# Each weight slab takes the place that comes free first, instead of a place by rotation

## The chip, the cores and the metric

The kernel runs on the 8 cores of one Trainium2 chip. All cores run the same program on their own 64 tokens and read the same weights; they do not exchange data. The metric is the device time in microseconds of the slowest core.

## The reference

One layer of a streaming encoder on 512 tokens of width 1024, float32 throughout. `h = RMSNorm(x)` goes through one input projection of 14,368 columns; three branches (a gated linear recurrence, a Mamba-2 scan and a cross-attention into 256 memory tokens) are gated, summed and projected; a SwiGLU block follows:

```
h = rmsnorm(x, norm_mix_pre[l]);  proj = h @ w_in[l]
y_hg  = hgrn2_mixer(hq, hf, hi, hog, ...)
y_ssm = mamba2_mixer(sz, sxbc, sdt, ...)
y_xa  = memory_cross_attention(xq, mem_n, w_mem_kv[l])
merged = gates[0]*(y_hg @ w_br_hg) + gates[1]*(y_ssm @ w_br_ssm) + gates[2]*(y_xa @ w_br_xa)
x = x + rmsnorm(merged @ w_out[l], norm_mix_post[l])
g, u = split(rmsnorm(x, norm_ffn_pre[l]) @ w_ffn_up[l])
x = x + rmsnorm((silu(g) * u) @ w_ffn_down[l], norm_ffn_post[l])
```

All the arithmetic that matters for time is matrix products with these weights. Each core needs every weight once.

## The kernel before

**The stream.** The weights are cut into 234 slabs of 128 x 1024 float32 (512 KB), numbered 0 to 233 in the order in which TensorE uses them. SyncE (SP) issues one DMA per slab, in that order (`load(n)`, L517; the DMA is L533). Nearly all of them are "direct" slabs, read by TensorE as the moving operand of products with 64 stationary columns (L704). The 32 slabs of the kinds `S` and `f` are split into a high part (ScalarE, L908) and a low part (GpSimd, L583) and used in products over all 512 tokens (L615).

**The order.** `STEPS` is one list, written by hand, that each engine walks for its own part. Steps that matter here: `("A","f",7)` uses the last split slab, number 135; `("X",half,k)` are eight products per half that read `xt` and `AT` (L628), with `("B","vi",0)` (slabs 140 to 143) after `X 0` and `("B","vi",1)` (slabs 144 to 147) after `X 1`; then come `brssm 3` (148 to 151), `brhg` (152 to 159), `out` (160 to 167), `up` 0 to 10 (168 to 211) and `down` (212 to 233).

**The places.** A slab lands in one of 41 places (`raw[SLOT[n]]`). Fifteen are there from the start. The others are lent by other tiles once these are dead: six after step `("sY",7)` (semaphore `ysm`), eight after slab 135, one after slab 139, three after `("hgC",3)` (`hg_ki`), one after `X 0 7`, one each after `X 1 1`, `X 1 3` and `X 1 5`, two after `X 1 7` (`ax`), and two after slab 147 (`FREED`, L211). Some must be given back before the `up` products (`LENT_UNTIL`).

**Which place a slab takes.** Before the change, the places rotate: `_free` is a list, a slab takes its first entry and puts it back at the end (L239 to L253). The new places of an entry of `FREED` are put in front of the list at a slab number that is worked out from the number of places so far (L232). SP then waits, before a load, for the slab that held the place last (`slab_used`, counted up by TensorE), or for the event that frees the new places, once for the whole group. Because SP issues in order, a load that waits holds all later ones.

Of the kernel before, what the change touches and what calls it, by code (L numbers as in the profile page):

```python
# [34 lines left out]
KT = D // P  # L35
TT = T // P
INNER = 2 * D
GROUPS = 8
# [23 lines left out]
COLS, _n = {}, 0  # L62
# [66 lines left out]
def slabs_of(kind, c):  # L129
    if kind == "brssm":  # L130
        return SSM_BATCH[c // 2][1] - SSM_BATCH[c // 2][0]
    if kind in PARTS:
        return PARTS[kind][c][2]
    return NSLAB_OF.get(kind, 4)
# [10 lines left out]
SLABS = []  # L145
# [19 lines left out]
NSLABS = len(SLABS)  # L165
# [24 lines left out]
SMALL, BANK_USE, _uses = {}, {}, {b: 0 for b in range(4, 8)}  # L190
# [7 lines left out]
HI_RING, RAW_RING = 2, 14  # L198


def slabs_before(step):
    at = STEPS.index(step)
    return sum(slabs_of(*s[1:]) for s in STEPS[:at] if s[0] in ("A", "B"))
# [8 lines left out]
FREED = [(OWN_DONE, None, (("W", 0),)),  # L212
         (None, ("sY", GROUPS - 1), (("G", 0), ("G", 4), ("G", 8), ("G", 12), ("AT", 8), ("FX", 0))),
         (LAST_F, None, tuple(("ACTS", a) for a in (0, 4, 8, 20, 24, 28)) + tuple(("HI", a) for a in (0, 4))),
         (None, ("hgC", XH - 1), (("KI", 8), ("KI", 12), ("Y", 16))),
         (None, ("X", 0, KT - 1), (("AT", 0),)),
         (None, ("X", 1, 1), (("V", 0),)),
         (None, ("X", 1, 3), (("V", 4),)),
         (None, ("X", 1, 5), (("V", 8),)),
         (None, ("X", 1, 7), (("V", 12), ("AT", 4))),  # L220
         (LAST_SLAB["vi", 1], None, (("KI", 0), ("KI", 4)))]


def freed_after(entry):
    return slabs_before(entry[1]) - 1 if entry[0] is None else entry[0]


FREED.sort(key=freed_after)
MORE_RAW, MORE_AT = [], []
for _slab, _step, _places in FREED:  # L230
    _first = freed_after((_slab, _step)) + RAW_RING + len(MORE_AT) + 1
    MORE_RAW.append((_first, len(_places), _slab, _step))  # L232
    MORE_AT += _places
RAW_SLOTS = RAW_RING + len(MORE_AT) + 1

TAIL_FIRST = {("G", 8): slabs_before(("B", "up", 0)), ("G", 0): slabs_before(("B", "up", 1)),
              ("G", 4): slabs_before(("B", "up", 1))}
LENT_UNTIL = {RAW_RING + _i: TAIL_FIRST[_place] for _i, _place in enumerate(MORE_AT) if _place in TAIL_FIRST}
SLOT, SLOT_BEFORE, SLOT_USE = [], [], []  # L239
_free, _last, _uses, _new = list(range(RAW_RING)) + [RAW_SLOTS - 1], {}, {}, RAW_RING  # L240
for _n in range(NSLABS):
    for _first, _count, _slab, _step in MORE_RAW:
        if _n == _first:
            _free = list(range(_new, _new + _count)) + _free
            _new += _count
    _free = [_s for _s in _free if _n < LENT_UNTIL.get(_s, NSLABS)]
    _s = _free.pop(0)
    _free.append(_s)
    SLOT.append(_s)
    SLOT_BEFORE.append(_last.get(_s))  # L250
    SLOT_USE.append(_uses.get(_s, 0))
    _last[_s], _uses[_s] = _n, _uses.get(_s, 0) + 1


SPLIT = [n for n in range(NSLABS) if SLABS[n][0] in ("f", "S")]
# [12 lines left out]
def layer(nc, x_in, x_own, pre_in, stream, wdt_in, cols_in, rows_in, valid_in, mem_in, memT_in, post_in, fpost_in, out):  # L268
    with ExitStack() as ctx:
# [143 lines left out]
        ysm, gate2, part = yg[0:OWN, :], yg[OWN:P, 0:D], yg[OWN:P, D:D + 512]  # L413
# [24 lines left out]
        for i, (region, off) in enumerate(MORE_AT + [("AT", 12)], RAW_RING):  # L438
            at = starts[region] + off
# [25 lines left out]
        def sem(name):  # L465
            if name not in sems:
                sems[name] = ctx.enter_context(nc.semaphore(name))
            return sems[name]
# [46 lines left out]
        @block.sync  # L515
        def _(sp):
            def load(n):  # L517
                if SLOT_BEFORE[n] is not None:

                    sp.wait_ge(sem("slab_used"), SLOT_BEFORE[n] + 1)  # L520
                for first, count, slab, step in MORE_RAW:
                    if n == first and slab is None:
                        if step[0] == "X":
                            sp.wait_ge(sem("ax"), KT * step[1] + step[2] + 1)
                        elif step[0] == "sY":
                            sp.wait_ge(sem("ysm"), GROUPS)
                        elif step[0] == "hgC":
                            sp.wait_ge(sem("hg_ki"), step[1] + 1)
                        else:
                            sp.wait_ge(sem("small"), SMALL[step] + 1)  # L530
                    elif n == first:
                        sp.wait_ge(sem("slab_used"), slab + 1)
                sp.dma_start(raw[SLOT[n]][:], stream[n]).then_inc(sem(f"raw_in{SLOT[n]}"), 16)  # L533

            for t in range(TT):
                sp.dma_start(h_tok[:, t, :], x_in[:, t, :]).then_inc(sem(f"x_in{t}"), 16)
                if t in (1, 2):
                    load(t - 1)
            for n in (FIRST_SLAB["S", 0], 2, 3):
                load(n)  # L540
            sp.dma_start(cols[:], cols_in).then_inc(sem("cols_in"), 16)
            sp.dma_start(wdt[:], wdt_in).then_inc(sem("wdt_in"), 16)
            sp.dma_start(rows[:], rows_in).then_inc(sem("rows_in"), 16)
            sp.dma_start(valid[:], valid_in).then_inc(sem("rows_in"), 16)
            for n in range(TT + 1, NSLABS):
                load(n)
            for half in range(2):
                sp.wait_ge(sem("o_ready"), half + 1)
                c = slice(512 * half, 512 * half + 512)
                sp.dma_start(out[:, c], o_row[:, c]).then_inc(sem("stored"), 16)  # L550
            sp.wait_ge(sem("stored"), 32)
# [1297 lines left out]
```

## Time and profile before

| | us |
|---|---|
| median of the 2 runs shown | 514.92 (503.97 and 525.88) |
| profiled execution, device time | 504.29 |
| its span on the slowest core (core 2) | 502.2 |
| spans of the 8 cores | 498.4 to 502.2 |
| TensorE busy | 484.9 (97% of the span) |
| mean DMA rate over the span | 260 GB/s |

The span goes from the first to the last instruction of a core. The device time is 2.1 us longer than the longest span. A page of the profile gives the busy time of each engine, the busy share and the DMA rate in 40 slices of 12.6 us, and the chain of work that ended last. The views used below are: the cores, the engines' waits, the instructions in order of time, the DMA issues of a stretch with their time to landing, and busy time by windows. SPq is SyncE's own queue, from which the DMAs of the slabs are issued.

### The profile page before, as it was taken

What the parts mean: (1) busy time and instruction counts of PE and PEld (TensorE: products, weight loads), DVE (VectorE), ACT (ScalarE), POOL (GpSimd) and SP (SyncE); (2) the same over time, 40 slices, a digit from 0 to 9 for tenths busy, and PEclk for the clock granted to TensorE, in tenths of its full rate; (3) what the DMA queues carried; (4) which work ended last, traced back from release to release, by engine and by line L of the source; (5) the groups of instructions that cost most, each with busy time, mean ns of one, the idle gap of its engine ahead of it and who ended that gap; (6) DMA issues with size and microseconds to landing.
All of it is one profiled execution on the core that took longest, in us unless ns stands there. A gap on an engine that the chain in (4) does not pass through costs nothing.

```text
span 502.2 us, 7000 instructions; the slowest of 8 cores (498.4 to 502.2 us)
## 1 busy us (share of the span) xinstructions
PE 484.9 (97%) x2560; PEld 304.9 (61%) x2560; DVE 265.7 (53%) x500; ACT 217.0 (43%) x374; POOL 80.5 (16%) x53
## 2 busy tenths in 40 slices
PE   6899999999999999999999999999999999999983
PEld 4486656666766586687765655666778853433331
DVE  2775588456655542964447637487651035533321
ACT  3723566224433725772222336854844323433311
POOL 2031132311321111131211212203000000000000
PEclk9999999999999999999999999999999999999999
DMA  8999778775568756434879987999799889999991
GB/s 240 311 337 326 224 227 253 233 250 178 209 181 276 221 204 193 133 136 140 253 235 318 318 312 222 307 340 343 273 298 337 282 247 339 339 336 324 327 334 60
DMA packets 39730, 130.78 MB, mean 260 GB/s; under 512 B 4305, under 2 KB 8657, under 8 KB 39442
## 3 DMA queue, kind: packets, MB, share of 16 engines
q1 hardware_dynamic: 35008, 125.36, 77.3%
q10 hardware_dynamic: 4690, 4.99, 3.5%
q8 instruction: 21, 0.34, 0.3%
q14 instruction: 11, 0.09, 0.1%
HBM read 130.07 MB, written 0.26 MB: 260 GB/s over the span
## 4 chain that ended last, share of the span: by engine, by line
PE 88%; DMA 7%; DVE 1%; ACT 1%; SPq 1%; issue 1%; DVEq 0%; ACTq 0%
PE bank L615 36%; PE bank L704 33%; DMA raw<-in_stream 7%; PE bank L628 4%; PE bank L712 2%; PE bank L817 2%; PE bank L838 2%; PE bank L828 1%; PE bank L872 1%; PE bank L855 1%; PE bank L831 1%; PE bank L840 1%; PE bank L778 1%; PE bank L682 1%; DVE G L1521 0%
## 5 line engine op out<-in xcount | busy, mean ns | idle before, releaser
L583 POOL TENSOR_TENSOR w_lo<-raw,w_hi 128x1024 fp32r<-128x1024 f32 x31 | 77.6, 2503 | 264.6 <-ACT w_hi L908 264.6
L615 PE MATMUL bank<-h_hi,w_hi 128*128 128x512 f32 (+1 forms) x264 | 105.2, 399 | 0.0
L615 PE MATMUL bank<-h_lo,w_hi 128*128 128x512 f32 (+1 forms) x264 | 101.5, 385 | 0.0
L615 PE MATMUL bank<-h_hi,w_lo 128*128 128x512 f32 (+1 forms) x264 | 101.5, 384 | 0.0
L974 ACT ACTIVATE btmp<-bank 64x512 f32<-64x512 f32 (+1 forms) x52 | 29.9, 583 | 122.9 <-PE bank L704 122.3
L704 PE MATMUL bank<-raw,own_st 128*64 128x512 f32 (+1 forms) x288 | 73.1, 599 | 1.5 <-DMA raw<-in_stream 1.1
L615 PEld LDWEIGHTS bank<-h_hi,w_hi 128*128 128x128 f32 x264 | 49.6, 188 | 24.9 <-issue 14.7
L1294 DVE SCALAR_TENSOR_TENSOR cv<-xpad,cols,cv 128x512 f32<-128x512 f32 x72 | 56.2, 780 | 2.5
L615 PEld LDWEIGHTS bank<-h_hi,w_lo 128*128 128x128 f32 x264 | 49.6, 188 | 10.1
L615 PEld LDWEIGHTS bank<-h_lo,w_hi 128*128 128x128 f32 x264 | 49.7, 188 | 9.4 <-issue 0.5
L1292 DVE TENSOR_SCALAR cv<-xpad,cols 128x512 f32<-128x512 f32 x24 | 15.1, 629 | 74.5 <-ACT xpad L941 69.2
L915 ACT ACT_TABLE_LOAD x32 | 41.1, 1283 | 18.5 <-DVE dte L1538 4.2
L704 PEld LDWEIGHTS bank<-raw,own_st 128*64 128x64 f32 (+1 forms) x288 | 21.9, 139 | 38.8 <-issue 36.6
L941 ACT ACTIVATE xpad<-bank 128x512 f32<-128x512 f32 x24 | 14.3, 595 | 58.2 <-PE bank L615 58.1
L704 PE MATMUL bank<-raw,h_st 128*64 128x512 f32 x160 | 35.4, 595 | 0.0
L908 ACT ACTIVATE w_hi<-raw 128x1024 fp32r<-128x1024 f32 x32 | 33.7, 1052 | 0.2
L628 PE MATMUL bank<-AT,xt 128*128 128x256 f32 x128 | 28.9, 383 | 0.6 <-ACT sxt L966 0.6
L628 PEld LDWEIGHTS bank<-AT,xt 128*128 128x128 f32 x128 | 23.9, 190 | 5.4 <-ACT sxt L966 1.4
L704 PE MATMUL bank<-raw,act_st 128*64 128x256 f32 (+1 forms) x132 | 21.1, 457 | 3.2 <-DMA raw<-in_stream 3.1
L704 PEld LDWEIGHTS bank<-raw,h_st 128*64 128x64 f32 x160 | 11.7, 137 | 20.3 <-issue 20.0
L1307 DVE TENSOR_TENSOR a_up<-bank,btmp 64x512 f32<-64x512 f32 x12 | 8.2, 682 | 23.0 <-ACT btmp L974 22.8
L704 PEld LDWEIGHTS bank<-raw,act_st 128*64 128x64 f32 x132 | 8.7, 136 | 14.2 <-DMA raw<-in_stream 6.4
(268 smaller groups left out, 565.6 us busy)
## 6 DMA issues: line engine op xcount, KB each, us to landing
raw<-in_stream SPq DMA_DIRECT2D x234, 512.0 KB, 10.6
h_tok<-in_x SPq DMA_DIRECT2D x4, 512.0 KB, 7.8
xt<-in_x ACTq DMA_DIRECT2D x4, 512.0 KB, 14.8
memT<-in_memT ACTq DMA_DIRECT2D x1, 1024.0 KB, 10.1
mem<-in_mem ACTq DMA_DIRECT2D x1, 1024.0 KB, 9.5
q_tok<-in_x_own ACTq DMA_DIRECT2D x1, 256.0 KB, 8.6
zg<-in_post ACTq DMA_DIRECT2D x1, 256.0 KB, 9.9
zg<-in_fpost ACTq DMA_DIRECT2D x1, 256.0 KB, 8.9
```

What stands on the lines that cost most here:

```text
L583: g.tensor_tensor(w_lo[SLOT[n]][:], raw[SLOT[n]][:], w_hi[ORDER[n] % HI_RING][:].bitcast(F32), ALU.subtract).then_inc(sem("lo_pool"), 1)
L615: last = mm(bank[use % 2][:, c], l[:, w], rr[:, k, c], start=k == 0 and j == 0, stop=k == KT - 1 and j == 2)
L628: last = mm(bank[use % 2][:, 0:4 * OWN], xt[:, k, t, :], AT[:, half, t].rearrange("p h t -> p (h t)"), start=t == 0, stop=t == TT - 1)
L704: last = mm(bank[2 + unit % 2][at, o0:o0 + width], st, raw[SLOT[n]][:, c0:c0 + width], start=first, stop=final)
L712: last = nc.tensor.transpose(bank[b][:, i * m:(i + 1) * m], tok[:, c0 + i * P:c0 + (i + 1) * P], ident[rowsl, rowsl])
L817: last = mm(bank[a][:, t * P + q * OWN:t * P + q * OWN + OWN], KI[:, b, q, t * P:(t + 1) * P], QT, start=True, stop=True)
L908: f(w_hi[ORDER[n] % HI_RING][:], raw[SLOT[n]][:], ACT.Copy).then_inc(sem("hi_ready"), 1)
L915: act.preload_act_table_set(name)
L941: ins = f(xpad[s % 2][:, 0:T], b[:], ACT.Copy)
L974: f(btmp[u % 2][dst, 0:w], bank[2 + u % 2][src, 0:w], ACT.Copy).then_inc(sem("b_tmp"), 1)
L1292: ch.step(TS(dst, x[:, 0:T], col("conv", 3 * CONVT + ct), col("cb", ct), ALU.mult, ALU.add))
L1294: last = STT(dst, x[:, d:d + T], col("conv", (3 - d) * CONVT + ct), dst, ALU.mult, ALU.add)
```

## The change

The rotation and the list of new places at fixed slab numbers are gone. Every place now carries a key: the position in `STEPS` at which it becomes free. A place that has held a slab gets the key of the step and sub-step that uses this slab (`use_key`), a lent place gets the key of the step that frees it. Each slab takes the place with the smallest key. The first use of a lent place carries a wait of its own for the event that frees it (`FIRST_WAIT`), so that a wait no longer covers a group of loads.

```
-MORE_RAW, MORE_AT = [], []
+def use_key(n):
+    kind, c, j = SLABS[n]
+    return STEPS.index(("A" if kind in ("f", "S") else "B", kind, c)), j
+
+MORE_AT, FREE_KEY, FREE_BY = [], {}, {}
 for _slab, _step, _places in FREED:
-    _first = freed_after((_slab, _step)) + RAW_RING + len(MORE_AT) + 1
-    MORE_RAW.append((_first, len(_places), _slab, _step))
-    MORE_AT += _places
+    for _place in _places:
+        _at = RAW_RING + len(MORE_AT)
+        FREE_KEY[_at], FREE_BY[_at] = use_key(_slab) if _step is None else (STEPS.index(_step), 9), (_slab, _step)
+        MORE_AT.append(_place)
...
 for _n in range(NSLABS):
-    for _first, _count, _slab, _step in MORE_RAW:
-        if _n == _first:
-            _free = list(range(_new, _new + _count)) + _free
-            _new += _count
-    _free = [_s for _s in _free if _n < LENT_UNTIL.get(_s, NSLABS)]
-    _s = _free.pop(0)
-    _free.append(_s)
+    _s = min((_at for _at in _free if _n < LENT_UNTIL.get(_at, NSLABS)), key=lambda at: _free[at])
+    assert _free[_s] < use_key(_n)
+    if _s not in _last and _s in FREE_BY:
+        FIRST_WAIT[_n] = FREE_BY[_s]
...
-                for first, count, slab, step in MORE_RAW:
-                    if n == first and slab is None:
...
-                    elif n == first:
+                if n in FIRST_WAIT:
+                    slab, step = FIRST_WAIT[n]
+                    if step is None:
                         sp.wait_ge(sem("slab_used"), slab + 1)
+                    elif step[0] == "X":
+                        sp.wait_ge(sem("ax"), KT * step[1] + step[2] + 1)
+                    elif step[0] == "sY":
+                        sp.wait_ge(sem("ysm"), GROUPS)
+                    else:
+                        sp.wait_ge(sem("hg_ki"), step[1] + 1)
                 sp.dma_start(raw[SLOT[n]][:], stream[n]).then_inc(sem(f"raw_in{SLOT[n]}"), 16)
```

Nothing else is changed: slabs, their order, and the instructions of the computing engines are the same; only the addresses of some places differ. Two places of SP's queue show what moves.

**SP around slab 124.** The first row is slab 123's load in both; `ysm` is counted up by the last VectorE operation of `sY 7`, and `slab_used` here is the use of slab 109. Before:

```order
L533 DMA raw3_88<-in_stream 128x1024 [waits slab_used]
L533 DMA raw14_180<-in_stream 128x1024 [waits ysm]
L533 DMA raw15_182<-in_stream 128x1024
L533 DMA raw16_184<-in_stream 128x1024
L533 DMA raw17_186<-in_stream 128x1024
```

With the change:

```order
L532 DMA raw3_88<-in_stream 128x1024 [waits slab_used]
L532 DMA raw4_89<-in_stream 128x1024 [waits slab_used]
L532 DMA raw15_182<-in_stream 128x1024 [waits ysm]
L532 DMA raw16_184<-in_stream 128x1024 [waits ysm]
L532 DMA raw17_186<-in_stream 128x1024 [waits ysm]
```

Slab 124 takes the place of slab 109 and no longer waits for `ysm`; slabs 125 to 129 take the same lent places as before, one of the six is left for slab 130.

**SP from slab 176 to slab 187.** `ax` counts the products `X`: the four waits on it stand for `X 1 1`, `X 1 3`, `X 1 5` and `X 1 7`. Before:

```order
L533 DMA raw1_86<-in_stream 128x1024 [waits slab_used]
L533 DMA raw33_218<-in_stream 128x1024 [waits ax]
L533 DMA raw34_220<-in_stream 128x1024 [waits ax]
L533 DMA raw35_222<-in_stream 128x1024 [waits ax]
L533 DMA raw36_224<-in_stream 128x1024 [waits ax]
L533 DMA raw37_226<-in_stream 128x1024
L533 DMA raw2_87<-in_stream 128x1024 [waits slab_used]
L533 DMA raw3_88<-in_stream 128x1024 [waits slab_used]
L533 DMA raw17_186<-in_stream 128x1024 [waits slab_used]
L533 DMA raw18_188<-in_stream 128x1024 [waits slab_used]
L533 DMA raw38_228<-in_stream 128x1024 [waits slab_used]
```

With the change:

```order
L532 DMA raw1_86<-in_stream 128x1024 [waits slab_used]
L532 DMA raw2_87<-in_stream 128x1024 [waits slab_used]
L532 DMA raw33_218<-in_stream 128x1024 [waits ax]
L532 DMA raw34_220<-in_stream 128x1024 [waits ax]
L532 DMA raw35_222<-in_stream 128x1024 [waits ax]
L532 DMA raw36_224<-in_stream 128x1024 [waits ax]
L532 DMA raw37_226<-in_stream 128x1024 [waits ax]
L532 DMA raw3_88<-in_stream 128x1024 [waits slab_used]
L532 DMA raw4_89<-in_stream 128x1024 [waits slab_used]
L532 DMA raw38_228<-in_stream 128x1024 [waits slab_used]
L532 DMA raw39_230<-in_stream 128x1024 [waits slab_used]
```

Slab 177 takes the place of slab 143 (use of it ends `vi 0`) ahead of the four waits on `ax`, and each of slabs 178 to 180 waits for the event for which its predecessor in the stream waited. From slab 188 on, every slab waits for the use of the same slab as before. Slab 169 goes likewise ahead of `hg_ki`, and slab 172 takes the last place freed by it.

## Rows read from the trace of the kernel before

**Rows 1.** The cores and the two dies: spans and granted clock.

```profile
core 2: 502.2 us, clock 0.998
...
die 0 (median of its cores): 500.1 us, clock 0.997
die 1 (median of its cores): 499.8 us, clock 0.996
```

**Rows 2.** The page, parts 1 and 2: engines, then 40 slices of the span.

```profile
PE 484.9 (97%) x2560; PEld 304.9 (61%) x2560; DVE 265.7 (53%) x500; ACT 217.0 (43%) x374; POOL 80.5 (16%) x53
...
DMA  8999778775568756434879987999799889999991
```

**Rows 3.** Chain of work that ended last, 470 to 502 us: start, length, what.

```profile
473.95 20.40 DMA raw<-in_stream
...
494.39 1.11 PE bank L704 x8
```

**Rows 4.** TensorE's waits, 405 to 500 us: total, times, longest.

```profile
PE bank L704 <- DMA raw<-in_stream: 3.1, 6, 1.6
```

**Rows 5.** TensorE in order of time, 478 to 496 us: start, length, idle before.

```profile
478.44 7.40 PE L704 MATMUL bank<-raw,act_st 128*64 128x512 f32 x52
486.56 1.08 PE L704 MATMUL bank<-raw,act_st 128*64 128x256 f32 x8 [0.73 <-DMA raw<-in_stream]
...
490.65 1.08 PE L704 MATMUL bank<-raw,act_st 128*64 128x256 f32 x8 [1.59 <-DMA raw<-in_stream]
...
493.15 1.08 PE L704 MATMUL bank<-raw,act_st 128*64 128x256 f32 x8 [0.16 <-DMA raw<-in_stream]
494.39 1.08 PE L704 MATMUL bank<-raw,act_st 128*64 128x256 f32 x8 [0.15 <-DMA raw<-in_stream]
```

**Rows 6.** Windows: PE, PEld, DVE, ACT, POOL busy, PEclk, DMA share, GB/s.

```profile
358.00:360.00 2.00, 2.00 (x16) 1.54 (x14) 0.53 (x3) 1.97 (x4) 0.00 (x0) 1.00 0.09 35
...
403.00:404.00 1.00, 1.00 (x24) 1.00 (x21) 0.00 (x0) 0.00 (x0) 0.00 (x0) 1.00 0.00 0
...
407.00:490.00 83.00, 80.47 (x426) 30.33 (x422) 33.98 (x74) 26.00 (x62) 0.00 (x0) 1.00 1.00 332
```

**Rows 7.** SP's waits, 280 to 500 us.

```profile
SPq L533 <- PE bank L628: 23.2, 5, 9.2
...
SPq L533 <- DVE yg L1675: 9.7, 1, 9.7
SPq L533 <- DVE KI L1528: 4.0, 1, 4.0
```

**Rows 8.** SP's issues in order of time, from narrow stretches.

```profile
302.64 0.33 SPq L533 DMA_DIRECT2D raw<-in_stream  x1
...
398.04 0.33 SPq L533 DMA_DIRECT2D raw<-in_stream  x1
...
401.49 0.33 SPq L533 DMA_DIRECT2D raw<-in_stream  x1
...
290.06 2.90 SPq L533 DMA_DIRECT2D raw<-in_stream  x4
```

**Rows 9.** Slab DMAs issued 414 to 474, then 401 to 401.8: median us to landing.

```profile
raw<-in_stream SPq DMA_DIRECT2D x40, 512.0 KB, 19.0
...
raw<-in_stream SPq DMA_DIRECT2D x1, 512.0 KB, 6.5
...
L533 SPq DMA_DIRECT2D raw<-in_stream x40: 487/1295/4121, 414.1 to 473.9; - x40
```

**Rows 10.** TensorE's waits, 280 to 470 us.

```profile
PE bank L628 <- ACT sxt L966: 0.6, 2, 0.4
```

**Rows 11.** TensorE in order of time, 383 to 412 us.

```profile
402.07 3.71 PE L704 MATMUL bank<-raw,sxt 128*64 128x128 f32 x64 [0.22 <-issue]
```

**Rows 12.** Window 405 to 480 us on core 3 and on core 2.

```profile
405.00:480.00 75.00, 74.53 (x374) 27.08 (x372) 32.05 (x68) 24.51 (x57) 0.00 (x0) 1.00 1.00 320
405.00:480.00 75.00, 74.54 (x385) 27.66 (x382) 32.06 (x68) 24.50 (x57) 0.00 (x0) 1.00 1.00 330
```

More of the change, by code:

```diff
@@ L221 @@
          (LAST_SLAB["vi", 1], None, (("KI", 0), ("KI", 4)))]
-def freed_after(entry):
-    return slabs_before(entry[1]) - 1 if entry[0] is None else entry[0]
-FREED.sort(key=freed_after)
-MORE_RAW, MORE_AT = [], []
+def use_key(n):
+    kind, c, j = SLABS[n]
+    return STEPS.index(("A" if kind in ("f", "S") else "B", kind, c)), j
+MORE_AT, FREE_KEY, FREE_BY = [], {}, {}
 for _slab, _step, _places in FREED:
-    _first = freed_after((_slab, _step)) + RAW_RING + len(MORE_AT) + 1
-    MORE_RAW.append((_first, len(_places), _slab, _step))
-    MORE_AT += _places
+    for _place in _places:
+        _at = RAW_RING + len(MORE_AT)
+        FREE_KEY[_at], FREE_BY[_at] = use_key(_slab) if _step is None else (STEPS.index(_step), 9), (_slab, _step)
+        MORE_AT.append(_place)
 RAW_SLOTS = RAW_RING + len(MORE_AT) + 1
@@ L238 @@
 LENT_UNTIL = {RAW_RING + _i: TAIL_FIRST[_place] for _i, _place in enumerate(MORE_AT) if _place in TAIL_FIRST}
-SLOT, SLOT_BEFORE, SLOT_USE = [], [], []
-_free, _last, _uses, _new = list(range(RAW_RING)) + [RAW_SLOTS - 1], {}, {}, RAW_RING
+SLOT, SLOT_BEFORE, SLOT_USE, FIRST_WAIT = [], [], [], {}
+_free = dict(FREE_KEY)
+_free.update({_at: (-1, _at) for _at in list(range(RAW_RING)) + [RAW_SLOTS - 1]})
+_last = {}
 for _n in range(NSLABS):
-    for _first, _count, _slab, _step in MORE_RAW:
-        if _n == _first:
-            _free = list(range(_new, _new + _count)) + _free
-            _new += _count
-    _free = [_s for _s in _free if _n < LENT_UNTIL.get(_s, NSLABS)]
-    _s = _free.pop(0)
-    _free.append(_s)
+    _s = min((_at for _at in _free if _n < LENT_UNTIL.get(_at, NSLABS)), key=lambda at: _free[at])
+    assert _free[_s] < use_key(_n)
+    if _s not in _last and _s in FREE_BY:
+        FIRST_WAIT[_n] = FREE_BY[_s]
     SLOT.append(_s)
     SLOT_BEFORE.append(_last.get(_s))
-    SLOT_USE.append(_uses.get(_s, 0))
-    _last[_s], _uses[_s] = _n, _uses.get(_s, 0) + 1
+    SLOT_USE.append(SLOT.count(_s) - 1)
+    _last[_s], _free[_s] = _n, use_key(_n)
 SPLIT = [n for n in range(NSLABS) if SLABS[n][0] in ("f", "S")]
@@ L520, in load @@
                     sp.wait_ge(sem("slab_used"), SLOT_BEFORE[n] + 1)
-                for first, count, slab, step in MORE_RAW:
-                    if n == first and slab is None:
[L523 to L530, printed above, removed]
-                    elif n == first:
-                        sp.wait_ge(sem("slab_used"), slab + 1)
+                if n in FIRST_WAIT:
+                    slab, step = FIRST_WAIT[n]
+                    if step is None:
+                        sp.wait_ge(sem("slab_used"), slab + 1)
+                    elif step[0] == "X":
[4 more added lines that the diff above has]
+                        sp.wait_ge(sem("hg_ki"), step[1] + 1)
                 sp.dma_start(raw[SLOT[n]][:], stream[n]).then_inc(sem(f"raw_in{SLOT[n]}"), 16)
```

## The prediction, made before the changed kernel had run

> **What bounds the kernel now.** I look at the cores first: core 2 is the slowest, both dies run at the same clock and within 0.3 us of each other [rows 1], so the execution is undisturbed and core 2 can stand for all. The page then says that TensorE is busy for 97% of the span [rows 2]. Taken alone, that would close the case: a change of SP's waits can give nothing. But the row of DMA shares under it is at 9 in each of the six slices before the last, and the chain ends in a transfer: the last slab is issued at 473.95 and lands 20.40 us later, TensorE's last products start 0.04 us after it [rows 3]. So I ask where TensorE idles in the last 95 us. It is 3.1 us in six waits, all for slabs [rows 4], and all before the last six slabs: work is unbroken from 478.44 for 7.40 us, to 485.8, and then each slab takes 1.08 us of products and a wait [rows 5]. **Two bounds meet at the end**: TensorE could be done 3.1 us sooner, and the stream of slabs is what holds it.
>
> When does that stream start to be unbroken? In the windows, the DMA engines stand still around 359 and around 403; from 407 to 490 their share is 1.00 at 332 GB/s [rows 6]. The last pause ends with the load issued at 401.49 [rows 8]. That is slab 180, the one that waits for `X 1 7`: TensorE's product chain `X` ends and `vi 1` starts at 402.07 [rows 11]. From there 54 slabs (180 to 233) follow each other without a gap. In this stretch SP's own waiting costs nothing: its issues take 1.3 us in the median where an issue elsewhere takes 0.33, and a slab lands 19.0 us after its issue, some 12 slabs of 1.6 us deep [rows 9]. The view of waits puts SP's idle time there down to TensorE, but the queue is full all the time.
>
> **The change, part by part.** What the change can give is therefore one number: how many slabs are already through when the last pause ends.
>
> *Slab 124 and its neighbours.* SP waited 9.7 us for `ysm`, until 302.64 [rows 7, 8]. Now slab 124 goes out when slab 109 has been used, which must lie within those 9.7 us, and the slabs up to 155 can land up to one slab time earlier. On the path this is worth **0**: TensorE waits for no slab between 280 and 470 us; the longest for another engine's result is of the size of the 0.6 us shown, for ScalarE [rows 10]. And the head start does not last: slabs 156 to 163 wait for the use of slab 135 in both kernels, the DMA engines drain to a share of 0.09 there [rows 6], and behind this pause both streams are at the same slab.
>
> *Slab 169 and slab 172.* The wait for `hg_ki` (4.0 us) now holds slab 170 instead of 169, and slab 172 is issued with that group instead of after `X 0 7` (most of the 9.2 us wait) [rows 7]. The DMA engines are at 9 tenths in those slices [rows 2], so there is a backlog and the landings stay as they are. **0** by itself.
>
> *Slabs 177 to 181.* These are issued one event earlier: 177 at the end of `vi 0`, 178, 179 and 180 after `X 1 1`, `X 1 3` and `X 1 5`. So slab 180 goes out at 398.04 instead of 401.49 [rows 8] and moves while the DMA engines were idle before; at 401.49 the restart begins with slab 181. From there **53 slabs instead of 54** stand behind the last pause. The pause itself stays, as two places cannot be had before `X 1 7`.
>
> *Slabs 184 to 187.* Before, 184 waited for the use of slab 148 (the first of `brssm 3`, which starts at 402.07 + 3.71 = 405.8). Now it waits for slab 145, half way through `vi 1`, at 402.07 + 3.71/2 = 403.9 [rows 11], 185 and 186 for slab 147, at 405.8, 187 for slab 149 as before. At 404 three slabs (181 to 183) are queued, 4.8 us of transfer, which lasts until 409, so none of these issues is late in either kernel. **0**.
>
> *The waits themselves.* SP has 16 more loads with a wait. A load with a wait costs 0.86 us of SP's time (four issues, the last of 0.33, in 2.90 us [rows 8]: 2.57/3), of which at most 0.86 - 0.33 = 0.53 is the wait. A slab needs 1.6 us on the DMA engines, so even a row of such loads is issued faster than it lands. **0**; if that cover were gone, the eight loads after the pause at 359 would pay 8 x 0.53 = 4.2 us, far from the end and ahead of another pause.
>
> *One slab in the final stretch.* 524,288 bytes at 332 GB/s are 1.58 us [rows 6]; at 320 GB/s, as on core 3, 1.64 [rows 12]. From the landings: slab 180 lands 6.5 us after 401.49 [rows 8, 9], at 408.0, the last at 494.35, so 53 slabs take 86.4 us, 1.63 each. The last ones follow each other at 1.25 us (490.65, 493.15 two later, [rows 5]), the fastest pace in these rows. So one slab less is worth between 1.25 and 1.64 us; I take **1.6**, since the slab that drops out shortens the full stretch and not its last slabs, and it is between 1.58 and 1.63. The Trainium skill (HBM Reference, Specifications) gives an effective 358 GB/s per core when both cores of a pair stream. By that a slab would be 1.46 us and the gain 1.5 us. The measured rate lies below this share, and it decides.
>
> It is covered by TensorE's reserve: 3.1 us of waits at the end against 1.6, so the DMA engines stay the bound and the whole slab comes through. The sum: 504.29 - 1.6 = **502.7 us**, with a span of 500.6 on core 2. Bounds: nothing at all (504.3) and the whole of TensorE's waits (504.29 - 3.1 = 501.2). The profiled execution stands by the lower of the two runs shown (503.97); their median of 514.92 lies 10.6 us above it and the other run 21.6, so I forecast against the profiled time, not the median.
>
> **Rivals.**
> 1. *The forecast*, 502.7.
> 2. *TensorE is the bound after all*, 504.3. By this the waits in the last six slabs are only the depth of the stream and come back whatever is issued earlier, for example because slab 180, issued at 398.04, still stands behind other slabs and leaves no pause filled. Against it: the engines show a share of 0.00 at 403 [rows 6], room for more than one slab. The same time results if the new order does not do what it says.
> 3. *More than one slab*, 501.2. With 184 to 187 queued sooner too, the slabs behind the pause could flow at a better rate than now and TensorE loses no time at all. Against: the queue is some 12 slabs deep all along [rows 9], and more depth does not raise a rate.
> 4. *Slower through the shared memory*, 506.4. All eight cores run the same program, and with the change all have one more transfer open between 398 and 404, so that they enter the last stretch closer together. The rate there is shared: 320 to 330 GB/s by core [rows 12], while the last slabs of a core, with others done, go at 1.25 us each [rows 5]. If the mean slab time rises by 0.03 us, from 1.63 to 1.66, the gain is eaten over 53 slabs (53 x 0.03 = 1.6); that is the point from which this decides. At 1.70 it costs 53 x 0.07 = 3.7, less 1.6, so +2.1. A loss of over 2% needs 1.63 + (10.1 + 1.6)/53 = 1.85. For it: the cores differ by 3% in rate already. Against: both of these cores have streamed at a share of 1.00 from 405 on in the kernel before, so there is little left to bring closer together.
>
> **How the numbers follow.** Forecast 0.66, rival 2 0.14, rival 3 0.07, rival 4 0.13. A change of under 2% is no change that a measurement of this kernel can be held to tell; all of the forecast, of rivals 2 and 3 and most of rival 4 lie inside. Faster by over 2% would need 10 us, more than TensorE idles at the end: 0.02. Slower by over 2% is the far end of rival 4 and what neither row nor rule shows: 0.04. Same: 0.94. The range goes from rival 3 less some 1.7 us for the difference between executions (499.5) to rival 4 and somewhat beyond, 508, since the two runs shown say that the upper side is the open one.
>
> **What would show it.** After the change: the load of slab 124 before 302 and SP's long wait for `yg` behind it; a load of slab 180 near 398; DMA engines still at a share near 0 around 403; TensorE's waits for slabs at the end down from 3.1 to about 1.5 us; the last landing near 492.7; the products in between unchanged. If TensorE's waits at the end are still 3.1 us, rival 2 or 4 holds, and the rate from 407 to 490 tells which: 332 GB/s or below 326. If they are under 0.5, rival 3. A wait of TensorE for a slab before 480 us would show that I have read the order of places wrongly.

## The result, and the profile after

The changed kernel takes 503.08 us in the median of 34 runs, the kernel before 504.32 in the median of 33. The ratio is 0.9976 with a 95% interval from 0.9965 to 0.9986: 1.2 us faster, between 0.7 and 1.8. That is no change by the bound of 2%, but it is a real one, somewhat smaller than one slab. In some executions, whatever the kernel, some cores run at a lower granted clock and the time is 522 us or more: the two medians count them, while the ratio and the times below leave them out (the medians are then 502.78 and 504.04), and mean spans are over the dies whose four cores ran at full clock. Where only one to three times are left, their number is given, and a mean span of the cores stands beside them, its standard error in parentheses.

The profiled execution took 501.35 us, less than any of the 34 runs, so its span (499.3 against 502.2) is not to be compared by itself. The stretches inside it can be. The page of the changed kernel, parts 1 and 2, shows the same 97% and the same last third as [rows 2]:

```profile
PE 484.6 (97%) x2560; PEld 305.1 (61%) x2560; DVE 267.6 (54%) x500; ACT 217.1 (43%) x374; POOL 80.4 (16%) x53
...
DMA  7999778775659765444779998999699989999993
```

SP's waits on core 0, 280 to 500 us (total, times, longest), answer to [rows 7]. The wait for `yg` (semaphore `ysm`) is down from 9.7 to 4.0 us, since slab 124 no longer waits for it:

```profile
SPq L532 <- PE bank L627: 22.4, 5, 9.3
...
SPq L532 <- DVE KI L1527: 4.2, 1, 4.2
SPq L532 <- DVE yg L1674: 4.0, 1, 4.0
```

SP's issues in order of time, from narrow stretches of core 0, answer to [rows 8]. Slab 124 goes out at 298.14 and slab 180 at 397.89; the load at 401.35, when `X 1 7` is done, is now slab 181:

```profile
298.14 0.33 SPq L532 DMA_DIRECT2D raw<-in_stream  x1
...
397.89 0.33 SPq L532 DMA_DIRECT2D raw<-in_stream  x1
...
401.35 0.33 SPq L532 DMA_DIRECT2D raw<-in_stream  x1
```

The windows of core 0 (PE, PEld, DVE, ACT, POOL busy, PEclk, DMA share, GB/s) answer to [rows 6]: the DMA engines now work through 400 to 401, on slabs 179 and 180, the pause at 402 is still there, and the rate behind it is what it was on the other cores:

```profile
358.00:360.00 2.00, 2.00 (x16) 1.51 (x15) 0.58 (x2) 1.97 (x4) 0.00 (x0) 1.00 0.00 0
...
400.00:401.00 1.00, 1.00 (x7) 0.81 (x5) 0.00 (x0) 0.10 (x1) 0.00 (x0) 1.00 0.79 320
...
402.00:403.00 1.00, 1.00 (x20) 1.00 (x22) 0.17 (x1) 0.00 (x0) 0.00 (x0) 1.00 0.00 0
...
407.00:490.00 83.00, 81.60 (x440) 31.52 (x436) 33.84 (x74) 26.01 (x62) 0.00 (x0) 1.00 1.00 324
```

TensorE in order of time at the end of core 0 answers to [rows 5]. Unbroken work now reaches to 487.98 and two waits are left, 1.3 us in all:

```profile
478.28 9.70 PE L703 MATMUL bank<-raw,act_st 128*64 128x512 f32 x76
488.30 1.08 PE L703 MATMUL bank<-raw,act_st 128*64 128x256 f32 x8 [0.32 <-DMA raw<-in_stream]
490.38 2.17 PE L703 MATMUL bank<-raw,act_st 128*64 128x256 f32 x16 [1.00 <-DMA raw<-in_stream]
```

And TensorE's waits, 405 to 500 us, on core 0 and then on core 2, the core of [rows 4]:

```profile
PE bank L703 <- DMA raw<-in_stream: 1.3, 2, 1.0
...
PE bank L703 <- DMA raw<-in_stream: 1.6, 4, 0.7
```

Over all eight cores the median of this sum falls from 2.1 to 1.3 us.

### The profile page after: what moved, and what is told of

It is laid out like the page before. It is cut to its first block, busy times and chain, and to the rows that moved or that the text cites. A ratio compares the mean times of both kernels' runs of the same rounds, so it can differ in the third digit from the quotient of the medians.

```text
span 499.3 us, 7000 instructions; the slowest of 8 cores (498.1 to 499.3 us)
## 1 busy us (share of the span) xinstructions
PE 484.6 (97%) x2560; PEld 305.1 (61%) x2560; DVE 267.6 (54%) x500; ACT 217.1 (43%) x374; POOL 80.4 (16%) x53
## 4 chain that ended last, share of the span: by engine, by line
PE 88%; DMA 7%; DVE 1%; ACT 1%; SPq 1%; issue 1%; DVEq 0%; ACTq 0%
PE bank L614 36%; PE bank L703 33%; DMA raw<-in_stream 7%; PE bank L627 4%; PE bank L711 2%; PE bank L816 2%; PE bank L837 2%; PE bank L827 1%; PE bank L871 1%; PE bank L854 1%; PE bank L830 1%; PE bank L839 1%; PE bank L777 1%; PE bank L681 1%; SPq L535 0%
## 5 line engine op out<-in xcount | busy, mean ns | idle before, releaser
L1293 DVE SCALAR_TENSOR_TENSOR cv<-xpad,cols,cv 128x512 f32<-128x512 f32 x72 | 58.1, 808 | 2.5
L703 PEld LDWEIGHTS bank<-raw,own_st 128*64 128x64 f32 (+1 forms) x288 | 21.9, 139 | 37.9 <-issue 36.2
L923 ACT ACTIVATE cv<-cv 128x512 f32<-128x512 f32 x24 | 14.9, 623 | 6.1 <-DVE cv L1293 6.0
```

Source lines behind the costliest of these rows:

```text
L703: last = mm(bank[2 + unit % 2][at, o0:o0 + width], st, raw[SLOT[n]][:, c0:c0 + width], start=first, stop=final)
L923: return f(dst, src, ACT.Silu, **scaled)
L1293: last = STT(dst, x[:, d:d + T], col("conv", (3 - d) * CONVT + ct), dst, ALU.mult, ALU.add)
```

## The experiments

Two theories are kept apart throughout. **The stream**: the end is set by the number of slabs behind the last pause of the DMA engines, at one fixed price each, with TensorE a little behind as the next bound. **TensorE or the queue's depth**: the waits at the end have another cause, or the gain came from the earlier queue as a whole. The runs were made on three chips: the three hold kernels and cut4 on one, brssm_first, tail_only, head_only and four_waits on a second, the others on a third. Each chip also ran the kernel before, and none of the three the changed kernel itself. All kernels are edits of the changed kernel. The edits that hold a load back add waits ahead of it:

```
+                for name, value in {180: (("ax", 16),)}.get(n, ()):
+                    sp.wait_ge(sem(name), value)
                 sp.dma_start(raw[SLOT[n]][:], stream[n]).then_inc(sem(f"raw_in{SLOT[n]}"), 16)
```

### How many slabs stand behind the pause

`ax` 16 is `X 1 7`. Slab 180 alone:

> The changed kernel, but the load of slab 180 waits for X 1 7 again; slabs 177 to 179 keep their earlier issue. Theory (the end is set by how many slabs stand behind the last pause of the DMA engines, 1.6 us each): 54 slabs again, so the whole gain is gone, 1.2 to 1.6 us slower than the changed kernel and within 0.3 us of the kernel before; TensorE's waits for slabs at the end back near 3 us. Rival (the gain came from the deeper queue as a whole, 177 to 179 and 184 to 187 included): most of it stays, near 503.1. Rival (TensorE is the bound): all three kernels the same.

Measured 505.58 and 506.84 us beside one run of the kernel before at 505.08.

The same edit with `177` instead of `180`:

> The changed kernel, but slab 177 already waits for X 1 7, and with it all behind it. Theory: 57 slabs stand behind the pause instead of 53, 4 x 1.63 = 6.5 us slower than the changed kernel, less nothing: 5 to 6.5 us above 503.1, so about 509; TensorE's waits at the end near 8 us. Rival (TensorE is the bound and the waits are only the depth of the stream): under 1 us slower.

Measured 509.72 us (one run).

And with `173`:

> The changed kernel, but slab 173 already waits for X 1 7, so 61 slabs stand behind the pause instead of 53. Theory: 8 x 1.63 = 13 us slower than the changed kernel, about 516, on one line with the kernel that holds from slab 177. If the memory that the cores share can make up for it with a better rate (rival 4 turned round), the slope is below 1.5 us for a slab.

Measured 518.04 us (one run).

Few runs, but the traces say more than the times, since each of the 234 slabs has an issue and a landing. I take as the restart the issue of the first slab that `X 1 7` releases, and average over the eight cores. The last column is the mean span, over five to seven executions on the chip of the hold kernels:

| kernel | slabs behind the pause | 20th landing after the restart | 53rd landing | last landing | mean span |
|---|---|---|---|---|---|
| changed | 53 | 37.9 us | 90.2 us | 90.2 us | not run there |
| before | 54 | 37.8 | 90.3 | 91.6 | 501.9 (0.3) |
| hold180 | 54 | 38.0 | 90.8 | 92.0 | 501.4 (0.3) |
| hold177_180 | 57 | 37.7 | 90.7 | 96.7 | 506.4 (0.2) |
| hold173_180 | 61 | 38.6 | 91.3 | 103.7 | 512.5 (0.1) |

The n-th slab behind the pause lands at about the same time, whatever kernel it is and whichever slab it is: within 1.1 us at the 53rd. The last landing moves by (103.7 - 92.0)/7 = 1.67 us for a slab among the three that ran on one chip, and their mean span by (512.5 - 501.4)/7 = 1.6; the forecast had 1.63. The kernel hold180 differs from the kernel before by the addresses of places and by the earlier issue of slabs 124, 169, 172, 177 to 179, 184 and 185. It is 0.5 us below it by the mean spans, with an error of 0.4, and not below it by its times, so neither the addresses nor those issues make the gain, or not the most of it. What this does to TensorE is its waits for slabs, 405 us to the end, on the slowest core of hold180, hold177_180 and hold173_180:

```profile
PE bank L705 <- DMA raw<-in_stream: 4.0, 9, 1.1
...
PE bank L705 <- DMA raw<-in_stream: 7.0, 13, 1.3
...
PE bank L705 <- DMA raw<-in_stream: 12.7, 26, 1.7
```

In hold173_180 the DMA engines stand still from 390 to 402 (share, then GB/s, at the end of the row), and from 407 on they run at 319 GB/s on this core, within the 317 to 332 of all cores of the kernels before and changed. A longer pause is not made up for:

```profile
390.00:395.00 5.00, 4.81 (x22) 3.91 (x21) 1.13 (x4) 1.82 (x5) 0.00 (x0) 1.00 0.00 0
395.00:400.00 5.00, 5.00 (x25) 4.40 (x24) 0.00 (x0) 1.42 (x3) 0.00 (x0) 1.00 0.00 0
...
407.00:490.00 83.00, 75.36 (x364) 24.99 (x360) 31.41 (x67) 23.92 (x56) 0.00 (x0) 1.00 1.00 319
```

### Where the gain stops

Here the slabs stay and their bytes go:

```
+                cut = slice(0, 128) if 200 <= n < 204 else slice(0, SLAB)
-                sp.dma_start(raw[SLOT[n]][:], stream[n])...
+                sp.dma_start(raw[SLOT[n]][:, cut], stream[n][:, cut])...
```

> The changed kernel, but slabs 200 to 203 transfer only 128 of their 1024 columns each, so part of the weights of two up products is left out; products and waits are all there. The stream behind the pause is shorter by 3.5 slabs, 5.6 us of transfer. Theory (two bounds, TensorE in reserve by its 1.3 to 1.6 us of waits): TensorE's waits for slabs go to 0 and the gain stops there, 1.3 to 1.6 us faster than the changed kernel, about 501.6. Rival (the stream alone sets the end): 5.6 us faster, about 497.5.

> The changed kernel, but slabs 200 to 207 transfer 128 of their 1024 columns, so a part of the weights of two up products is left out. The stream is 7 slabs shorter, 11.4 us. Theory: the gain stops where TensorE is the bound, as with four cut slabs: 89.2 us from the restart to TensorE's last product, 2.2 us faster than the changed kernel, about 501, and no waits for slabs. Rival (the stream alone): 11 us faster.

Measured 500.07 us (one run) for four, and 499.97 and 500.75 for eight. Seven slabs less are not better than three and a half. TensorE in order of time at the end of core 0 of the kernel with eight cut slabs has no wait left, and its spans, of which the first and the last core have the shortest and the longest, lie close together:

```profile
477.42 12.29 PE L704 MATMUL bank<-raw,act_st 128*64 128x512 f32 x100
```

```profile
core 0: 496.5 us, clock 0.997
...
core 7: 497.9 us, clock 0.998
```

From the restart to TensorE's last product it takes 89.2 us in both, on every core, within 0.1. The mean of the changed kernel is 91.4 and that of the kernel before 92.8. So in these two traces TensorE had 3.6 us in reserve before and has 2.2 left. On the chips of the cut kernels the reserve before was larger: their mean span is 497.0 (0.1) in both, 4.9 us below that of the kernel before there (501.9, 0.3). The expectations of these two runs priced the floor at 501.6 and 501, and the runs lie 0.3 to 1.5 us lower. One part of this can be seen, as the metric is the slowest core. In 14 executions of the kernel before, the slowest core ended 2.1 us behind the mean of the eight, in three of the cut kernels 1.1.

The small dose was to lie between:

> The changed kernel, but slab 200 transfers 128 of its 1024 columns, so a part of the weights of one up product is left out. The stream is 7/8 of a slab shorter. Theory: 7/8 x 1.63 = 1.4 us faster than the changed kernel, since TensorE has 2.2 us in reserve there; last landing 88.8 us after the restart.

There is no time to set beside the others, but there is a mean span, 498.6 us (0.1, four executions). On the same chip the kernel before is at 501.9 (0.3), the kernel late177_179 below, which also has 53 slabs behind the pause, at 500.5 (0.3, three executions), and cut8 at 497.0 (0.1). So the small dose does lie between, 1.9 us (0.4) below 53 whole slabs where 1.4 was forecast. The last landing does not resolve it. On cores 0, 1, 4 and 5 of the profile it is 90.4 us after the restart, where 88.8 was expected; late177_179 has 91.4 and the changed kernel, on another chip, 90.2.

### Which part of the change gives it

The two halves of the change, each alone. Slab 124 back behind `ysm`:

> The changed kernel, but the load of slab 124 waits for ysm again: only the part of the change behind slab 168 is left. Theory: all the gain is there, the same time as the changed kernel (503.1), 0.2 to 0.3% below the kernel before. Rival (the earlier stretch has a share): nearer to 504.3.

And slabs 169 to 185 back behind their old events, only slab 124 early:

> The changed kernel, but slabs 169, 172, 177 to 180, 184 and 185 wait for the events for which they waited before: only the part at slab 124 is left. Theory: the same time as the kernel before, within 0.1%; last landing 91.6 to 92 us after the load of slab 180.

On one chip, with 14 undisturbed runs of the kernel before: the tail part alone is at 0.9972 (0.9956 to 0.9989), the head part alone at 1.000 (0.998 to 1.002). The whole gain is the tail part's. The mean spans are 500.2 (0.1) and 501.8 (0.2), beside 501.5 (0.1) for the kernel before: 1.6 us between the two halves. The last landing after the restart agrees: 91.1 and 92.9 us. Both kernels have the new addresses.

Within the tail part, slabs 177 to 179 were put back and only slab 180 left early (with slab 179, at `X 1 5`):

> The changed kernel, but slabs 177 to 179 wait for X 1 1, X 1 3 and X 1 5 as before; only slab 180 keeps its earlier place, with slab 179. Theory (only the number of slabs behind the last pause counts): still 53 behind it, the same time as the changed kernel, 0.2 to 0.3% below the kernel before. Rival (the depth of the queue before the pause): the gain is gone.

Measured 504.44, 505.12 and 503.65 us beside one run of the kernel before at 505.36. The mean spans, 500.5 (0.3, three executions) against 501.9 (0.3, seven), say 1.4 us less, with an error of 0.4: the gain is there without slabs 177 to 179. The last landing is 91.4 us after the restart; the kernels before and changed have no trace from this chip. The trace also shows that slab 180 lands 3.1 us after the restart instead of 1.1, as slabs 179 and 180 now go out together. Whether that costs a part of the slab is not shown.

### What a wait costs SP

The prediction had charged up to 0.53 us for each additional wait of SP. In the changed kernel the first three loads behind `ysm`, each with a wait, go out in 1.28 us on core 2, the last of them taking 0.43:

```profile
301.75 1.28 SPq L532 DMA_DIRECT2D raw<-in_stream  x3
```

That is (1.28 - 0.43)/2 = 0.42 us from issue to issue. The kernel before, where the second and third have no wait, issues them at 302.64, 303.01 and 303.49, which is the same 0.42. So four long fulfilled waits were put ahead of each of the last 109 loads:

```
+                if n >= 125:
+                    for t in range(TT):
+                        sp.wait_ge(sem(f"x_in{t}"), 16)
```

> The changed kernel with four more waits, all long fulfilled, before each load from slab 125 on. If a wait costs SP 0.53 us, the bound that the prediction took, a load takes SP 4 x 0.53 + 0.4 = 2.5 us, more than the 1.63 us of a slab, SP becomes the bound of the last 53 slabs and the kernel is some 45 us slower. If a fulfilled wait costs 0.1 us or less, as the loads after ysm in the changed kernel suggest (three issues in 1.28 us with a wait each), a load takes 0.8 us and nothing changes.

Measured 0.9989 of the kernel before (0.9968 to 1.001), not some 1.09. The mean span, 500.2 (0.2), is that of tail_only on the same chip. The same loads behind `ysm`, with five waits each, go out at 0.50 us from issue to issue, (1.33 - 0.33)/2, on core 7:

```profile
302.23 1.33 SPq L535 DMA_DIRECT2D raw<-in_stream  x3
```

So four more fulfilled waits cost 0.08 us, or 0.02 us each, and the kernel does not show it.

### A kernel that uses the reserve

If places are what the pause lacks, using four slabs sooner gives four. `brssm 3` needs nothing that `X 1` makes:

```
-    ("B", "vi", 1), ("hgQ", 1), ("hgN", 1), ("B", "brssm", 3), ("B", "brhg", 0), ("T", "hg", 1), ("lastload",), ("merge", "brssm", 3),
+    ("B", "vi", 1), ("hgQ", 1), ("hgN", 1), ("B", "brhg", 0), ("T", "hg", 1), ("lastload",),
...  # and behind ("B", "vi", 0), ("hgQ", 0), ("hgN", 0):
+    ("B", "brssm", 3), ("merge", "brssm", 3),
```

> The changed kernel with the product brssm 3 (4 slabs) and its merge moved ahead of the eight products X 1. Four slabs are used 10 us sooner, so four more places are free while the products X 1 use no slab. Theory: the pause of the DMA engines at 403 goes or shrinks by up to 4 slabs; the end is then TensorE's: the stretch from the restart to TensorE's last product is 91.4 us in the changed kernel and 89.2 us where slabs were cut, so 2.2 us faster than the changed kernel, about 500.9, with TensorE's waits for slabs near 0. Rival (the pause comes from SP's latency and not from places): no gain. Rival: the moved product makes ScalarE or VectorE late for the products X 1 and costs what it gives.

Measured 504.91 us (one run) beside the kernel before at 504.53 to 507.28, median 505.8. The mean span is 500.8 (0.2), against 501.5 (0.1) for the kernel before and 500.2 (0.1) for tail_only there: no better than the changed kernel. The profile tells why. The pause is mostly filled: the share of the DMA engines on core 0 is 0.70 or more up to 404 and low for only two microseconds behind it.

```profile
402.00:404.00 2.00, 2.00 (x12) 1.51 (x11) 0.00 (x0) 0.58 (x2) 0.00 (x0) 1.00 0.78 289
...
404.00:405.00 1.00, 0.78 (x14) 0.67 (x14) 0.42 (x1) 0.36 (x1) 0.00 (x0) 1.00 0.20 82
405.00:406.00 1.00, 1.00 (x23) 1.00 (x20) 0.00 (x0) 0.00 (x0) 0.00 (x0) 1.00 0.35 78
```

On core 0, TensorE waits for no slab at the end, but for something else. Its waits on core 0, 360 to 500 us, are headed by one for VectorE, the norm ahead of `T hg 1`, which `brssm 3` had covered:

```profile
PE bank L711 <- DVEq L1615: 2.9, 1, 2.9
```

In order of time it stands between two parts of `brhg`. Core 0, then core 1:

```profile
407.98 1.92 PE L703 MATMUL bank<-raw,hg_st 128*64 128x512 f32 x8
412.83 0.43 PE L711 MATMUL bank<-ident,zg 64*128 64x64 f32 x4 [2.94 <-DVEq L1615]
413.19 5.37 PE L703 MATMUL bank<-raw,hg_st 128*64 128x512 f32 x24
...
412.56 0.43 PE L711 MATMUL bank<-ident,zg 64*128 64x64 f32 x4 [2.94 <-DVEq L1615]
412.92 7.07 PE L703 MATMUL bank<-raw,hg_st 128*64 128x512 f32 x24
```

So 2.2 us of reserve were bought with 2.9 us of a new wait, and on some cores with more. The same 24 products take 5.37 us on core 0 and 7.07 on core 1. On core 1 the granted clock falls to its lower level (0.50 of full speed, 1.2 GHz) about half a microsecond after the wait and stays there for some 3 us:

```profile
414.00:415.00 1.00, 1.00 (x4) 0.24 (x2) 0.00 (x0) 0.00 (x0) 0.00 (x0) 0.50 0.97 295
```

Cores 1, 2 and 4 show this, and cores 0, 3 and 5, after the same wait, do not; from the issue that `X 1 7` releases to the last product the first three take 90.3 to 90.4 us and the others 88.7 to 89.1. The metric is that of the slowest core, so the price of the new wait here is up to 2.9 + 1.7 us. Filling the wait with the transposes that are free to move:

> The kernel with brssm 3 moved ahead of X 1, and in addition the transposes T xo moved ahead of T hg 1, where TensorE then waits 2.9 us for the norm of the recurrence. They take 0.9 us of that wait. Theory: no waits for slabs at the end, the new wait down to 2.0 us, so the time is 0.2 us below the changed kernel at best, 502.9; no kernel of this order beats it clearly.

There is no time to set beside the others; the mean span is 501.4 (0.2, six executions), against 501.9 (0.3) for the kernel before and 500.5 (0.3) for late177_179 on this chip. In the profile TensorE waits for no slab on any core, and on core 0 for 2.3 and 1.0 us at the two transposes:

```profile
PE bank L711 <- DVEq L1615: 2.3, 1, 2.3
PE bank L711 <- DVE zg L1374: 1.0, 1, 1.0
```

That is 3.3 us where the kernel with `brssm 3` alone had 2.9 + 0.5 at these two: next to nothing is gained. The clock falls behind this wait too, on cores 0, 5, 6 and 7 and not on 1 and 4.

## Why the prediction was right, and where it was not

**What bounds the kernel** held. The end of the stream is the bound and TensorE the next one; hold173_180 and cut8 show both sides. TensorE at 97% was not the answer, as rival 2 would have had it: with no waits for slabs the kernel is some 3 us faster than the changed one (500.0 to 500.8 us against 503.08).

**Slab 124: worth 0.** Right, and shown by head_only at 1.000 (its mean span is even 0.4 us, with an error of 0.2, above that of the kernel before; why is open). The pause at 359 is where the head start ends; slab 156 is issued at 358.62 on core 0, and the DMA share is 0.00 from 358 to 360.

**Slabs 169 and 172: 0**, and **184 to 187: 0.** Not tested one by one. The 20th landing is at the same time in the kernels before and changed, though slabs 184 to 187 wait for other uses in them, which says that none is late; hold180, with slab 169 early, shows no gain.

**One slab at 1.6 us.** The mechanism is right, the size a little too large for the time: 1.2 us (0.7 to 1.8) in the runs, 1.4 us by the mean last landing (91.6 less 90.2), 1.67 by the slope of the three hold kernels and 1.6 between the two halves of the change. Its bounds, 1.25 to 1.64, lie across the upper half of the interval of the runs, and 502.7 stands against 503.08. Whether the first slab is worth less than each of the next seven is not resolved.

**TensorE's reserve** was mis-sized. The prediction read 3.1 us in the view of waits of one core [rows 4], and so put rival 3, the whole reserve, at 501.2. The cut kernels put it at 3.6 us as a mean over the cores of that trace, of which the view shows only 2.1 as the median, and at 4.9 us by the mean spans on two other chips. What the view leaves out is clear in one place only. On core 6 of the kernel before, the granted clock falls to 0.50 at 490.5 us, behind a wait of 0.79 us for a slab. The last product there ends 2.1 us after the last landing, where the other cores take 1.1. The rest is open. A floor is better measured by taking the cause away.

**The waits of SP** were misread, and this is the step that failed. The prediction took 0.86 us between loads with a wait [rows 8] as SP's own pace and charged up to 0.53 us for a wait. SP's waits in that stretch, 290 to 294 us, show that the four loads waited for TensorE's products on slabs, so the row shows TensorE's pace and not SP's:

```profile
SPq L533 <- PE bank L704: 3.9, 4, 2.4
```

A fulfilled wait measured 0.02 us. The bound was harmless here because the step put it behind the cover of the DMA engines; for the kernel with four more waits it gave some 45 us that do not exist.

**Rival 4**, the shared rate, did not come: the 53rd slab behind the pause lands at 90.2 us with the change and at 90.3 without it. By the test that the prediction set (332 or below 326) it would have been called, as core 2 went from 332 to 324 GB/s. But core 2's 332 was the fastest of the eight, as [rows 12] already hint; from 407 to 480 the mean over the cores is 325.5 before and 324.9 after. The landing curve was the better test. The Trainium skill (HBM Reference, Specifications (TRN2)) gives an effective 358 GB/s per core. The rates from 407 to 490 lie below it, at 317 to 332 over the cores of both kernels.

**What would show it** came: slab 124 at 298.1, `yg` behind it at 4.0 us, slab 180 at 397.9, a share of 0.00 at 402, TensorE's waits at 1.3 to 1.6 us. The last landing was forecast at 492.7 for core 2 and is at 491.15 there, at 491.4 on core 0; the mean over the cores moved from 492.2 to 490.9.

## What to carry to other kernels

Where a long stream ends a kernel, look for the last point at which the DMA engines stand still and count the transfers behind it. Only what moves a transfer to the other side of that point is worth anything, one transfer's time each, and only until the next engine's reserve is used up; head starts earned ahead of an earlier pause are lost in it. Before charging for a wait, check whether the pace of the row that prices it belongs to the engine that waits or to the one waited for. And a step that is moved to free places may have been the cover of a chain elsewhere, at the price of the uncovered wait and, on cores where the clock falls behind it, of slower products.

## What the runs showed of the hardware that I had not expected

- Four more fulfilled waits ahead of a DMA cost SP 0.08 us: 0.50 us from issue to issue with five waits, 0.42 with one and with none.
- The landings after a restart follow one curve, to within 1.1 us at the 20th (37.7 to 38.6 us) and at the 53rd slab (90.2 to 91.3), for a pause of 2 or of 12 us alike. A longer pause, or a deeper queue at its end, gave no burst beyond it.
- With the stream as the bound, the cores of one execution end 2.8 to 5.3 us apart (14 executions of the kernel before on one chip) or 1.2 to 6.2 (28 of the changed kernel); with TensorE as the bound, 1.4 to 2.8 (three executions of the cut kernels).
- Behind one and the same wait of 2.9 us on TensorE the granted clock fell to 0.50 for some 3 us on cores 1, 2 and 4 and not on 0, 3 and 5. It made 24 products take 7.07 us instead of 5.37.
